# Pairs of heads turned at once, and three orders of work, in a second transformer block

## The diff under test

Index heads and mixer heads have 64 columns. Now two neighbouring heads are turned by one transpose of 128 columns, so that an even head lies on partitions 0 to 63 and an odd one on 64 to 127. Keys that all heads share (those of the index heads and of branch A) are laid out twice side by side and turned once. In the third branch (C) the squares move from VectorE to ScalarE, and its sums, scaling and rotation from beside the projection into the rounds of the index heads. Three orders change: beside the projection the low cut of its last step comes ahead of the second branch's rotation; at the opening of a projection or feed-forward that isn't cut by tile, both halves of the next step's weights are cut behind the second tile; before the merge the second step's weights are cut ahead of the last attended columns (on VectorE, one half ahead and one behind).

```diff
@@ -37,6 +37,7 @@
 IDX_HEADS, TOPK = 8, 64
+IDX_PAIRS = IDX_HEADS // 2
 ROT2 = 16
@@ -126,7 +127,7 @@
 for _name, _c in _heads:
-    _qk.append((_name, _c * (2 if _name[0] == "memory" else 1)))
+    _qk.append((_name, {"memory": 2 * _c, "mix2": _c // 2}.get(_name[0], _c)))
 QKTURN, _ = numbered(_qk)
@@ -223,6 +224,8 @@
+        INDEX_KEYS, SHARED_KEYS = ropeb, U[:, :, 0:2 * HD]
         SM = S[:, 2048:3072].rearrange("p (b t n) -> p b t n", b=2, t=2)
@@ -310,6 +313,7 @@
         s_added = sem("residual_added")
+        s_third = sem("third_branch_squared")
         s_moe_rt, s_moe_sc, s_moe_e, s_moe_x = sem("router_cut"), sem("router_scored"), sem("choice_gap"), sem("choice_exp")
@@ -800,24 +804,29 @@
+        def half_rows(h):
+            return slice(h % 2 * HD, h % 2 * HD + HD)
         def tensor_index(l):
...
             for i in range(IDX_ROUNDS):
-                if i < IDX_HEADS:
-                    at(T, s_ih, n0 + i if i >= 1 else 0)
-                    for j in range(2):
-                        for t in range(NT):
-                            c0 = IQ + i * HD if j == 0 else IK
-                            tr = T.transpose(bank[6][0:HD, (2 * j + t) * P:(2 * j + t + 1) * P], Z[:, t, c0:c0 + HD], ident[:, :])
+                if i < IDX_HEADS and i % 2 == 0:
+                    g = i // 2
+                    at(T, s_ih, IDX_PAIRS * l + g if g >= 1 else 0)
+                    for t in range(NT):
+                        if g == 0:
+                            T.transpose(bank[6][:, (2 + t) * P:(3 + t) * P], INDEX_KEYS[:, t, :, :].rearrange("p a b -> p (a b)"), ident[:, :])
+                        tr = T.transpose(bank[6][:, t * P:(t + 1) * P], Z[:, t, IQ + g * P:IQ + (g + 1) * P], ident[:, :])
                     tr.then_inc(s_it, 1)
...
                     b = h % 2
-                    T.wait_ge(s_ih, n0 + h + 1)
+                    T.wait_ge(s_ih, IDX_PAIRS * l + h // 2 + 1)
                     at(T, s_irelu, n0 + h - 1 if h >= 2 else 0)
                     for t in range(NT):
-                        q, kk = QKF[0:HD, b, 0, t * P:(t + 1) * P], QKF[0:HD, b, 0, SEQ:2 * SEQ]
+                        q, kk = QKF[half_rows(h), 1, h // 2 % 2, t * P:(t + 1) * P], QKF[half_rows(h), 1, 0, SEQ:2 * SEQ]
                         mm = T.matmul(halves(b)[:, t, seen(t)], q, kk[:, seen(t)], start=True, stop=True)
@@ -833,7 +842,7 @@
                 T.wait_ge(s_av_out, h0 + 4)
-                T.wait_ge(s_qkh, QKTURN["mix2", l] + 16)
+                T.wait_ge(s_qkh, QKTURN["mix2", l] + 8)
             elif j < 3:
@@ -846,19 +855,23 @@
+        PAIR_COLUMNS = [(B2Q, B2K), (B2Q + P, B2K + P)] + [(C2Q + h * P, C2K + h * P) for h in range(4)] + [(A2Q, None), (A2Q + P, None)]
         def tensor_mix2(l):
...
             for i, (a, b_, c_, d_) in rounds(heads):
-                if a is not None:
-                    d = heads[a]
+                if a is not None and a % 2 == 0:
+                    g = a // 2
                     if a in (0, 4):
...
-                    T.wait_ge(s_ih, IDX_HEADS * (l + 1))
-                    at(T, s_qkh, n0 + a if a >= 1 else 0)
-                    for j in range(2):
+                    T.wait_ge(s_ih, IDX_PAIRS * (l + 1))
+                    at(T, s_qkh, n0 + g if g >= 1 else 0)
+                    for j in range(2 if g < 7 else 1):
                         for t in range(NT):
-                            ins = T.transpose(bank[6][0:HD, (2 * j + t) * P:(2 * j + t + 1) * P], (d["q"], d["k"])[j](t), ident[:, :])
+                            x = SHARED_KEYS[:, t, :] if (g, j) == (6, 1) else Z[:, t, PAIR_COLUMNS[g][j]:PAIR_COLUMNS[g][j] + P]
+                            ins = T.transpose(bank[6][:, (2 * j + t) * P:(2 * j + t + 1) * P], x, ident[:, :])
                     ins.then_inc(s_qkt, 1)
@@ -871,14 +884,15 @@
                     b = b_ % 2
-                    T.wait_ge(s_qkh, n0 + b_ + 1)
+                    g = b_ // 2
+                    T.wait_ge(s_qkh, n0 + g + 1)
                     if b_ < 2:
...
                         T.wait_ge(s_max, h0 + b_ - 1)
-                    x = QKF[qk_at(heads, b_, 0)]
+                    x, y = QKF[half_rows(b_), 0, g % 2, 0:SEQ], QKF[half_rows(b_), 0, g % 2 if g < 7 else 0, SEQ:2 * SEQ]
                     for t in range(NT):
-                        ins = T.matmul(halves(b)[:, t, seen(t)], x[:, t * P:(t + 1) * P], x[:, SEQ:2 * SEQ][:, seen(t)], start=True, stop=True)
+                        ins = T.matmul(halves(b)[:, t, seen(t)], x[:, t * P:(t + 1) * P], y[:, seen(t)], start=True, stop=True)
                     ins.then_inc(s_sc, 1)
@@ -1260,12 +1274,12 @@
-        def vector_linear(name, read=None, beside=(), next_cut=True, first_cut=True):
+        def vector_linear(name, read=None, beside=(), next_cut=True, first_cut=True, cut_beside=()):
             pieces = iter(beside)
...
                 s = STEP[name] + i
-                if (next_cut or i < n - 1) and (first_cut or i > 0):
+                if (next_cut or i < n - 1) and (first_cut or i > 0) and i + 1 not in cut_beside:
                     lo_cut(s + 1)
@@ -1317,12 +1331,11 @@
             s = STEP[TAKES[name]] + 1
-            lo_cut(s, (0,))
             if TAKES[name][0] in BY_TILE:
-                lo_cut(s, (1,))
+                lo_cut(s)
             lo_tile(name, 1, gain_of(name))
             if TAKES[name][0] not in BY_TILE:
-                lo_cut(s, (1,))
+                lo_cut(s)
@@ -1368,9 +1381,9 @@
-        def head_scale(c0, heads, gains, n):
+        def head_scale(c0, heads, gains, n, tiles=range(NT)):
             need_root(n)
-            for t in range(NT):
+            for t in tiles:
                 x = Z[:, t, c0:c0 + heads * HD].rearrange("p (h d) -> p h d", d=HD)
@@ -1478,6 +1491,8 @@
             for t in range(NT):
+                V.tensor_copy(INDEX_KEYS[:, t, :, :], Z[:, t, IK:IK + HD].unsqueeze(1).to_broadcast([P, 2, HD]))
+            for t in range(NT):
                 i = V.tensor_scalar(Z[:, t, IW:IW + IDX_HEADS], Z[:, t, IW:IW + IDX_HEADS], (IDX_HEADS * HD) ** -0.5, None, ALU.mult)
@@ -1486,11 +1501,11 @@
             head_scale(B2Q, 8, [(0, 4, gain(2)), (4, 4, gain(3))], n + 1)
+            lo_cut(STEP["in2", l] + 6)
             turn_by_angles(B2Q, 8)
...
             yield
-            arrived(5)
-            head_squares(C2Q, 16)
             for j in range(2):
@@ -1498,12 +1513,30 @@
             yield
-            head_scale(C2Q, 16, [(0, 8, gain(4)), (8, 8, gain(5))], n + 2)
-            turn_by_angles(C2Q, 16)
+        def vector_prepare_third(l):
+            n = ROOT["prep2", l] + 2
+            for t in range(NT):
+                V.wait_ge(s_third, NT * l + t + 1)
+                i = V.tensor_reduce(ss[:, t * 16:(t + 1) * 16], U[:, t, :].rearrange("p (h d) -> p h d", d=HD), AX.X, ALU.add)
+            settle(i)
+            V.tensor_scalar(ss[:, 0:NT * 16], ss[:, 0:NT * 16], 1.0 / HD, 1e-6, ALU.mult, ALU.add).then_inc(s_sums, 1)
+            yield
+            yield
+            for t in range(NT):
+                head_scale(C2Q, 16, [(0, 8, pb[:, 4 * HD:5 * HD]), (8, 8, pb[:, 5 * HD:6 * HD])], n, (t,))
+                yield
+            for t in range(NT):
+                rotate(heads3(Z[:, t, :], C2Q, 16), 16, ROT2 // 2, rope2[:, t, :, :], [rawd[:, j, CH:] for j in range(2)])
+                yield
+            for t in range(NT):
+                V.tensor_copy(SHARED_KEYS[:, t, :].rearrange("p (a d) -> p a d", d=HD), Z[:, t, A2K:A2K + HD].unsqueeze(1).to_broadcast([P, 2, HD]))
             V.wait_ge(s_lame, l + 1)
...
             V.wait_ge(s_ready, DEPTH + 3 * l + 3)
+            yield
@@ -1569,6 +1602,7 @@
             n0 = IDX_HEADS * l
+            third = vector_prepare_third(l)
             for i in range(IDX_ROUNDS):
@@ -1580,6 +1614,7 @@
                 lo_gates(l, i)
+                next(third, None)
@@ -1654,8 +1689,9 @@
                 lo_gates(l, IDX_ROUNDS + i)
-            lo_cut(STEP["merge2", l] + 1)
+            lo_cut(STEP["merge2", l] + 1, (0,))
             lo_attended(l, 3)
+            lo_cut(STEP["merge2", l] + 1, (1,))
@@ -2002,7 +2038,7 @@
                 vector_open(("in2", l))
-                vector_linear(("in2", l), read_scaled_to(Z, ("in2", l)), beside=vector_prepare_2(l), first_cut=False)
+                vector_linear(("in2", l), read_scaled_to(Z, ("in2", l)), beside=vector_prepare_2(l), first_cut=False, cut_beside=(6,))
                 vector_index(l)
@@ -2067,14 +2103,13 @@
                 hi_cut(s, range(begun, 2))
-            hi_cut(s + 1, (0,))
             if TAKES[name][0] in BY_TILE:
-                hi_cut(s + 1, (1,))
+                hi_cut(s + 1)
             if name in RMS:
...
             if TAKES[name][0] not in BY_TILE:
-                hi_cut(s + 1, (1,))
+                hi_cut(s + 1)
             if name in RMS:
@@ -2117,6 +2152,11 @@
+        def square_third(l, t):
+            await_read(K, STEP["in2", l] + 5, t)
```

(29 more changed lines are left out.)

## The program it belongs to

```python
def hybrid_mixer_2(h, cos, sin, w_in, qk_g, lam_p, subln_g, w_branch, w_out, lam_init):
    proj = h @ w_in                       # 1024 -> 3272 columns and 3 x 1024 gates
    (qa, ka, va, qi, ki, wi, qb, kb, vb, qc, kc, vc, ga, gb, gc) = jnp.split(proj, offsets, axis=-1)
    qa = rope(rmsnorm(qa.reshape(B, S, 4, 64), qk_g[0]), cos, sin)   # 4 heads
    ka = rope(rmsnorm(ka, qk_g[1]), cos, sin)                        # one key for all 4
    qi = rope(qi.reshape(B, S, 8, 64), cos, sin)                     # 8 index heads
    ki = rope(ki, cos, sin)                                          # one key for all 8
    o_a = dsa_attention(qa, ka, va, qi, ki, wi)    # keeps the 64 keys of the highest index score
    qb = rope(rmsnorm(qb.reshape(B, S, 4, 64), qk_g[2]), cos, sin)
    kb = rope(rmsnorm(kb.reshape(B, S, 4, 64), qk_g[3]), cos, sin)
    o_b = moba_attention(qb, kb, vb)
    qc = rope(rmsnorm(qc.reshape(B, S, 4, 2, 64), qk_g[4]), cos, sin)
    kc = rope(rmsnorm(kc.reshape(B, S, 4, 2, 64), qk_g[5]), cos, sin)
    lam = exp(sum(lp[0] * lp[1])) - exp(sum(lp[2] * lp[3])) + lam_init
    o_c = diff_attention(qc, kc, vc, lam, lam_init, subln_g)
    merged = sigmoid(ga) * (o_a @ Wa) + sigmoid(gb) * (o_b @ Wb) + sigmoid(gc) * (o_c @ Wc)
    return merged @ w_out
```

## The kernel as it stood

| | |
|---|---|
| time, median of 3 (lowest to highest) | 3082.74 us (3082.51 to 3098.83) |
| the profiled execution's own time | 3073.54 us |
| its span in the profile | 3072.2 us |
| mean granted TensorE clock, share of full speed | 0.982 |
| PE (TensorE matmul) busy | 2912.0 us, 95% |
| DVE (VectorE) busy | 2060.3 us, 67% |
| ACT (ScalarE) busy | 1559.7 us, 51% |
| POOL (GpSimd) busy | 128.7 us, 4% |
| chain that ended last, by engine | PE 83%, DVE 9%, ACT 3%, DMA 3% |

### Profiler output for the unedited kernel

The page is one execution under the profiler, slowest core; times in us unless marked ns, Lnnn a source line. Parts: engine busy times, 40 slices in busy tenths (PEclk is TensorE's granted clock), DMA queues, the critical chain, the costliest instruction groups (busy, mean ns, idle before and its releaser), DMA issues.

```text
span 3072.2 us, 36414 instructions
## 1 busy us (share of the span) xinstructions
PE 2912.0 (95%) x13901; PEld 2399.9 (78%) x13901; DVE 2060.3 (67%) x2731; ACT 1559.7 (51%) x1941; POOL 128.7 (4%) x139
## 2 busy tenths in 40 slices
PE   7999899899999999999999899999899999999899
PEld 5787778777777888888888678877678788777787
DVE  5776544567748888998889754676654545766544
ACT  3454344245335777777778543436343534355433
POOL 2100000110000000000000000110000000200000
PEclk9999999999999999999999899999999999999999
DMA  7425365552446999999999555542365564432553
GB/s 219 164 79 182 110 207 181 134 193 97 158 164 256 362 333 337 370 360 343 337 353 366 198 194 192 169 141 90 118 198 191 177 193 165 158 131 83 178 192 124
DMA packets 302404, 629.48 MB, mean 205 GB/s; under 512 B 19768, under 2 KB 136560, under 8 KB 302224
## 3 DMA queue, kind: packets, MB, share of 16 engines
q1 hardware_dynamic: 281952, 553.52, 51.6%
q10 hardware_dynamic: 15248, 58.72, 5.5%
q0 software_dynamic: 5024, 14.82, 2.2%
HBM read 625.94 MB, written 1.05 MB: 204 GB/s over the span
## 4 chain that ended last, share of the span: by engine, by line
PE 83%; DVE 9%; ACT 3%; DMA 3%; issue 1%; POOL 0%; SPq 0%; ACTq 0%; DVEq 0%; POOLq 0%
PE bank L567 22%; PE bank L569 21%; PE bank L568 21%; PE bank L738 9%; DVE w_lo L1219 4%; ACT w_hi L2028 2%; PE bank L698 1%; PE bank L973 1%; PE bank L881 1%; PE bank L890 1%; DMA raw_gu<-in_w_in 1%; PE bank L749 1%; DMA raw_gu<-in_w_out 1%; PE bank L993 1%; PE bank L627 1%
## 5 line engine op out<-in xcount | busy, mean ns | idle before, releaser
L567 PE MATMUL bank<-w_hi,xT_hi 128*128 128x512 f32 (+2 forms) x2544 | 1009.0, 397 | 71.5 <-DVE w_lo L1219 23.9
L569 PE MATMUL bank<-w_hi,xT_lo 128*128 128x512 f32 (+2 forms) x2544 | 986.0, 388 | 0.0
L568 PE MATMUL bank<-w_lo,xT_hi 128*128 128x512 f32 (+2 forms) x2544 | 985.1, 387 | 0.0
L1219 DVE TENSOR_TENSOR w_lo<-raw_gu,w_hi 128x2048 fp32r<-128x2048 f32 (+1 forms) x266 | 595.4, 2263 | 224.7 <-ACT w_hi L2028 223.7
L2028 ACT CAST w_hi<-raw_gu 128x2048 fp32r<-128x2048 f32 (+1 forms) x266 | 495.8, 1889 | 455.8 <-DMA raw_gu<-in_w_in 139.2
L567 PEld LDWEIGHTS bank<-w_hi,xT_hi 128*128 128x128 f32 x2544 | 484.2, 190 | 182.6 <-issue 47.4
L569 PEld LDWEIGHTS bank<-w_hi,xT_lo 128*128 128x128 f32 x2544 | 483.2, 190 | 99.1
L568 PEld LDWEIGHTS bank<-w_lo,xT_hi 128*128 128x128 f32 x2544 | 484.9, 191 | 91.1 <-issue 1.0
L1683 DVE TENSOR_TENSOR down_lo<-raw_down,down_hi 128x2048 fp32r<-128x2048 f32 x55 | 126.1, 2293 | 311.6 <-ACT down_hi L2219 311.6
L2219 ACT CAST down_hi<-raw_down 128x2048 fp32r<-128x2048 f32 x55 | 104.9, 1907 | 242.2 <-PE bank L738 242.2
L1739 DVE TENSOR_TENSOR w_lo<-gates,w_hi 128x1024 fp32r<-128x1024 f32 (+1 forms) x150 | 168.5, 1166 | 0.9 <-DVE row_params L1788 0.6
(11 more groups left out here) (340 smaller groups left out, 3887.5 us busy)
## 6 DMA issues: line engine op xcount, KB each, us to landing
raw_gu<-in_w_in SPq DMA_DIRECT2D x168, 512.0 KB, 4.6
raw_down<-in_ffn_w_down ACTq DMA_DIRECT2D x55, 1024.0 KB, 5.0
raw_gu<-in_moe_w_gu SPq DMA_DIRECT2D x90, 512.0 KB, 7.5
raw_gu<-in_ffn_w_gate SPq DMA_DIRECT2D x88, 512.0 KB, 4.4
raw_gu<-in_ffn_w_up SPq DMA_DIRECT2D x88, 512.0 KB, 5.6
gates<-in_moe_w_gu SPq DMA_DIRECT2D x82, 512.0 KB, 7.1
gates<-in_moe_w_down SPq DMA_DIRECT2D x66, 512.0 KB, 6.0
raw_gu<-in_moe_w_down SPq DMA_DIRECT2D x48, 512.0 KB, 6.3
```

The source lines that it names most:

```text
L567: T.matmul(acc, ah[:, tok], bh, start=start, stop=False)
L568: T.matmul(acc, ah[:, tok], bl, start=False, stop=False)
L569: return T.matmul(acc, al[:, tok], bh, start=False, stop=stop)
L1219: V.tensor_tensor(wl[:, par, 4 * u:4 * u + 4, 0:width], rawg[:, 4 * u:4 * u + 4, 0:width], wh[:, par, 4 * u:4 * u + 4, 0:width].bitcast(F3 ...
```

## Measured

Faster: a run takes 1.4% less time than it did.

The changed kernel takes 3042.68 us, the median of four runs (3039.09 to 3043.57), against 3082.62 us before: a ratio of 0.986, 95% interval 0.9822 to 0.9898, or 39.9 us.

The account below looks back on a forecast made before the run. TensorE, busy for 95% of the span, was taken as the bound, so only its own work or waits counted. Terms of 15, 12, 8 and 7 us sum to 42 us off 3082.62, giving 3042 us, range 3025 to 3064.

Parts of the forecast that it names:

- forecast sum of 42 us: Saving expected in the second block's two layers: 15 us of transposes, 12 merge, 8 end of projection, 7 last feed-forward's opening.
- new collisions: Third branch's scaling, spread over VectorE's index rounds, might collide; set against a clock kept up by shorter waits, neither sized.
- Transposes: Index heads and mixer, second block: 112 fewer transposes at 0.13 us each on a TensorE fed without gaps, about 15 us.
- Merge: Merge's first product waits 7.6 us a layer; cutting weights first in ScalarE's idle time saves about 6 a layer, 12 in all.
- End of the projection: Third branch's squares, sums and a cut leave VectorE's path there, freeing the bank: about 4 of 7 us a layer, 8 in all.
- Openings: Last feed-forward's opening: second tile no longer stands behind a cut that waits for its load, saving 7 of 8.0 us.
- The strongest way to the other side: Index rounds: spread work and ScalarE's squares delay the gates' cuts, TensorE starves in most rounds, near 3100 us; slower given 0.03.

## Looking back

### Why the prediction was right

The time was forecast at 3042 us, within 3025 to 3064, and it is 3042.68. The forecast sum of 42 us has 40.5 us against it in the second block's trace. The main cause is TensorE, which was busy for 95% of the span: 112 transposes fewer save it 13.6 us of work, and three long waits of it were cut by 26.4 us. The largest single part is the order before the merge, 15.6 us in the trace.

The mechanisms were right; that the total came out within 2 us is in part luck, in three ways.

- The terms missed in opposite directions. For the stretch of projection, index and attention the forecast was 23 us (15 for the transposes, 8 for the end of the projection), and the trace has 16.9. For the merge and the openings it was 19, and the trace has 23.6.
- The forecast left the clock out of the sum, set against new collisions, without a size for either. New or longer waits took 6.1 us back. TensorE's busy time fell by 20.1 us, 6.5 us more than the transposes, and most of these 6.5 us lie in stretches with as many matmuls as before and a higher granted clock. So the two did cancel, but nothing in the forecast showed that they would.
- The whole time scatters by more than the miss: 19 executions of the kernel before, run beside the four kernels with a part put back, had a median of 3089.17 us, against the 3082.62 that the result is taken from.

Putting the parts back one at a time, the others left in, cost in their own stretches 17.1 us for the order before the merge, 10.5 us for the turning of pairs, 9.0 us for the order at the openings and 7.6 us for the third branch's move together with the last low cut. These sum to 44.2 us, more than 40.5. In the merge, 1.5 us of the difference is matmul time: the clock granted there was 0.78 with the old order put back, and 0.85 in the kernel before. The rest is within the scatter of a stretch that two kernels share, up to 2.3 us.

- **Transposes, forecast 15 us; 13.6 us of work, 10.5 us of time.** The count times 0.13 us was right as TensorE's work: summed from start to start, less idle, they took 11.7 and 11.5 us in the two layers before and 4.8 us in each after. The condition that made it count, a TensorE without gaps in those rounds, held for the most part: with the turning of pairs undone alone, the stretch of projection, index and attention took 5.7 and 4.9 us more in the two layers, 10.5 us in all. As a saving of time the term was 4.5 us too large. Of the 13.6 us, 1.7 went into waits, since the gates' read and other reads are now waited for longer (the gates' 0.3 us a layer became 0.8); the remaining 1.3 us or so went into other matmuls, and no run shows why.
- **Merge, forecast 12 us; measured 15.6.** The step was right: ScalarE idled for 4.41 us before the last attended transposes, and cutting weights there took the cut off the path. The wait fell from 7.6 to 1.4 us a layer, 6.2 us, as forecast. The term was too small, since the clock was put at nothing: after the wait of 7.6 us the first three matmuls start 0.59 and 0.42 us apart, after that of 1.4 us 0.34 and 0.24, as two timelines show, of the kernel before and of the changed one:

```profile
2173.14 0.80 PE L567 MATMUL bank<-w_hi,down_hi 128*128 128x512 f32 x1 [7.60 <-DVE down_lo L1664]
2173.73 0.63 PE L568 MATMUL bank<-w_lo,down_hi 128*128 128x512 f32 x1
2174.15 0.63 PE L569 MATMUL bank<-w_hi,down_lo 128*128 128x512 f32 x1
```

```profile
2164.80 0.50 PE L571 MATMUL bank<-w_hi,down_hi 128*128 128x512 f32 x1 [1.40 <-DVE down_lo L1700]
2165.14 0.40 PE L572 MATMUL bank<-w_lo,down_hi 128*128 128x512 f32 x1
2165.38 0.40 PE L573 MATMUL bank<-w_hi,down_lo 128*128 128x512 f32 x1
```

In the merge of the first layer the granted clock rose from 0.85 to 1.00, and the same 58 matmuls took 13.0 us instead of 14.8. In the kernel before, the clock was at its lower level, 1.2 GHz instead of 2.4, for 6.8 us of that stretch, and 2.2 us of them lie inside the wait (windows view: PE busy, clock):

```profile
2170.90:2173.14 2.24, 0.01 (x1) 0.50 0.71 198
2173.14:2177.73 4.59, 4.59 (x11) 0.50 0.95 355
```

The matmuls took only 1.8 us longer there, since part of the low clock fell on a TensorE that was waiting. The Trainium skill, "TensorE: Matmul & The Clock Gate", section Terms, prices such time at the throttled time times the missing share, which would be 3.4 us here as an estimate. The trace has about half of that.
- **End of the projection, forecast 8 us; measured 7.6.** With the third branch's squares and sums off VectorE and one cut moved ahead, the longest wait for the bank fell from 5.7 to 1.5 us a layer, by the 4 us that were forecast. A new wait took 1.4 to 1.6 us back, which the forecast didn't have. The changed kernel's timeline shows how it comes about:

```profile
2041.91 0.50 PE L571 MATMUL bank<-w_hi,xT_hi 128*128 128x512 f32 x1 [1.48 <-DVE projected L1247]
...
2044.15 1.90 ACT L2064 CAST w_hi<-raw_gu 128x2048 fp32r<-128x2048 f32 x1 [2.97 <-DMA raw_gu<-in_w_in]
2045.95 0.58 ACT L2181 COPY scratch<-bank 128x512 f32<-128x512 f32 x1
...
2046.59 0.92 PE L830 MATMUL bank<-scratch 64*128 64x128 f32 x4 [1.64 <-ACT scratch L2181]
```

In ScalarE's program the 0.58 us copy of the first index pair stands behind a cut, which waited 2.97 us for its load; TensorE, which now comes there earlier, waits 1.64 us for the copy. With the third branch's move and the last low cut undone, this wait is absent and the two layers' stretches take 7.6 us more: 4.8 us of waits and 2.8 us of matmul time, the latter at a lower granted clock (0.98 against 0.99 and 1.00). So the term's size came out because two things that it left out, the new wait and the clock, nearly cancelled. How much of it belongs to the third branch and how much to the cut, no run shows.
- **Openings, forecast 7 us; measured 8.0.** In the kernel before, ScalarE's cut of the next weights waited 5.84 us for its load, and the second tile's low part (`xT_lo`) came behind it:

```profile
2229.46 1.91 ACT L2028 CAST w_hi<-raw_gu 128x2048 fp32r<-128x2048 f32 x1 [5.84 <-DMA raw_gu<-in_ffn_w_up]
...
2233.61 2.15 DVE L1306 SCALAR_TENSOR_TENSOR xT_lo<-bank,col_params,xT_hi 128x128 fp32r<-128x128 f32 x8
...
2234.87 0.47 PE L567 MATMUL bank<-w_hi,xT_hi 128*128 128x512 f32 x1 [3.96 <-DVE xT_lo L1306]
```

Now the tile comes first, and the wait of 4.0 us at it is gone in both layers. The waits for the feed-forward's product grew by about 1 us a layer (the longest from 0.9 to 1.6 us) and gave a part back. In the first layer the matmuls also took 1.6 us less, at a clock of 1.00 instead of 0.99; in the second they took the same. The four kernels with the new order and the two with the old one differ by 6.6 us on average, so 8.0 is nearer the upper end.
- **The strongest way to the other side, near 3100 us,** was that the spread work of the third branch would starve TensorE in most index rounds. It didn't: one wait a layer came in there, the 1.4 to 1.6 us above, and the waits of the whole stretch, without one of 0.6 us that all the kernels have, fell from 7.3 us a layer to 6.1 and 6.5.

### What to carry to other kernels

When the busiest engine is fed nearly without gaps, count its instructions and price them start to start, and expect a part of that work to come back as waits: 13.6 us of transposes were worth 10.5 us here. Turning two neighbouring heads of 64 columns at once took as long as turning one. In an engine's program, put the work that waits for nothing into the idle time ahead of the work that waits for the bottleneck, and look for short copies that stand behind a cut which waits for a load. To know what each part of a change is worth, undo it alone and compare stretches of the trace: adding up waits from two traces gave 2 to 5 us here for a part that measured 7.6, since it left out matmul time at a lower clock. And when a forecast sum comes out, compare it term by term: 23 us forecast for one stretch were 16.9, and 19 for the others were 23.6.

### What was not expected of the hardware

Shortening a wait from 7.6 to 1.4 us gave back 7.7 us and not 6.2, since the granted clock of that stretch rose from 0.85 to 1.00: the second and third matmul behind the wait start 0.24 us apart instead of 0.42.

Four transposes of 128 by 64 and four of 128 by 128 both take 0.53 us from the first's start to the next matmul's, 0.13 us each, though the records of a single one last 272 to 275 ns: the spacing is what TensorE pays, and it is what the saving was counted by. The Trainium skill, "TensorE: Matmul & The Clock Gate", section Part 4, gives about 275 ns for one transpose of bf16 in a kernel. The float32 records here agree with it in length.
